# Sums of weight quarters moved from VectorE to GpSimd, with another order of the staging copies and of the last remainders in front of conv_down

## The chip, the cores and the metric

The kernel runs on one core of one Trainium2 chip. The core has five engines that run their own instruction streams and meet at semaphores: TensorE (PE, matrix products), VectorE (DVE), ScalarE (ACT), GpSimd (POOL) and SyncE (SP), which here only issues DMA transfers. The metric is the device time of one execution in microseconds.

## The reference, cut to what matters

One transformer block is followed by a second one on a stream of 512 tokens of width 1024, all in float32. The two places that matter are the two feed-forward parts. The first is a gated unit, the second one has a depthwise convolution of width 3 in front of its gate:

```python
def swiglu(h, w_gate_up, w_down):            # first block, D_FF = 2816
    g, u = jnp.split(h @ w_gate_up, 2, axis=-1)
    return (jax.nn.silu(g) * u) @ w_down

def conv_ffn(h, w_up, conv_w, conv_b, w_down):   # second block, hidden width 2816
    u = causal_depthwise_conv(h @ w_up, conv_w, conv_b)
    gate, up = jnp.split(u, 2, axis=-1)
    return (jax.nn.silu(gate) * up) @ w_down
```

## The kernel before

**Products in three parts.** Every large product keeps float32 accuracy by splitting each operand into a high part (`w_hi`, `a_hi`, rounded) and a remainder (`w_lo`, `a_lo`): `three` issues hi·hi, lo·hi and hi·lo into one accumulator. ScalarE makes the high parts (`split_hi`, `operands_hi`, `sides_hi`), and VectorE the remainders (`split_lo` at L1511, `operands_lo` at L2169, `sides_lo` at L2163); GpSimd does a few of them (`pool_splits`, L811). Weights come in chunks of 128x2048 into two buffers `raw`, with two buffers each of `w_hi` and `w_lo`. A chunk is 48 matrix instructions of 512 columns. A chunk's remainder (semaphore `weights_split`) lets TensorE begin it, and lets SyncE load the chunk after the next.

**The product ffn_up** (22 chunks; the first block's gate and up weights) opens on the two token halves of the stream: VectorE's chain `scale_and_add` (L1574, L1577) and `lo` (L1581) hands TensorE one k-tile at a time, while TensorE is already working on it. After that VectorE's loop `gated` scales each chunk's two tiles (`scaled`, L2017), which frees their PSUM banks (`freed`), multiplies the two halves (L2036) and splits the next weights.

**Sums of quarters.** The last product, conv_down, is done by Winograd's form of Strassen's method with seven products where eight would stand. It needs sums and differences of the four quarters of each of 11 weight pairs of `ffn_w_down_2`. These sums do not depend on the stream, so they are made early, beside ffn_up: SyncE loads the four quarters of a pair into `quarter_set` (`load_quarters`), VectorE makes four sums in place (`sums_of_quarters`, L2045 to L2050, 128x512 each), and SyncE writes the result to DRAM (`store_sums`, `sums_dram`). There is one `quarter_set`, so a pair's load waits until the pair before has been stored. A SyncE wait holds everything behind it, the weight loads among it.

**The end of conv_up and conv_down.** conv_up (22 chunks) runs `convolved` on VectorE: two scaled tiles, four taps for each of two halves (L2217, L2220), and a product with the gate (L2229) whose semaphore `hidden_written` marks the hidden pair as made. conv_down is 22 steps (`STEPS`): steps 0 to 10 have four products (24 matrix instructions of 512 columns, operands 128x2048), steps 11 to 21 have three (18 instructions, operands 128x1536). For each step `sides` makes sums of the hidden activations (L2154 to L2157), `sides_lo` their remainders, `operands_lo` those of the weights; five buffers hold loaded operands, and the buffer of step 4 lies over the arena region in which conv_up's last hidden values are made, so its load waits for the last L2229. At the boundary between steps 10 and 11 ScalarE copies three finished products out of PSUM (`staged`, L1487), because step 11 writes the same banks; TensorE waits for copy n before product n of step 11 (`product_staged`). The order of all this work is written out by hand in each engine's program: an engine executes its instructions strictly in that order.

Lines of the kernel before are used throughout; in the changed file they are 13 higher between the new GpSimd function and the place in `gated` where the old one stood (L1581 becomes L1594, L2017 becomes L2030), and behind that the same or at most two off.

Of the kernel before, what the change touches and what calls it, by code (L numbers as in the profile page):

```python
# [109 lines left out]
def two_blocks_kernel(nc, A, out):  # L110
# [39 lines left out]
    with ctx:  # L150
# [495 lines left out]
        def _(sp):  # L646
# [35 lines left out]
            def load_with_quarters(ch):  # L682
                load_chunk(ch)
                turn = ch.i + ch.o // 2
                if isinstance(turn, int) and turn == 0:
                    return
                if ch.o % 2 == 0:
                    load_quarters(turn - 1)
                else:
                    store_sums(turn - 1)  # L690

            def load_with_last_quarters(ch):
                load_chunk(ch)
                if ch.first_of_gemm:
                    load_quarters(PAIRS_K - 1)
                elif ch.second_of_gemm:
                    store_sums(PAIRS_K - 1)
# [70 lines left out]
        def _(pool):  # L768
# [96 lines left out]
            pool.wait_ge(mask_ready, 3)  # L865
            for _, name, pre in OPENED.values():
                sum_squares(norms[name])
            split_lo(Chunk(G["dil_in"], 0, 6, 0))
            add_residual("ffn_post", y_ffn)
            for k in (4, 6):  # L870
# [70 lines left out]
        def _(act):  # L941
# [549 lines left out]
            for t in STEPS[3:]:  # L1491
                operands_hi(t)
                if t.c + 1 < len(STEPS):
                    sides_hi(STEPS[t.c + 1])
                if t.c == PAIRS_K + 1:
                    staged(1, P1_BANK, staged_1)
                    staged(2, P5_BANK, staged_5)
                    staged(3, P7_BANK, staged_7)
# [3 lines left out]
        def _(dve):  # L1502
# [516 lines left out]
            def gated(ch):  # L2019
                if ch.first_of_gemm:  # L2020
                    dve.wait_ge(norms["ffn_pre"].rstd, 1)
                if not third(ch):
                    split_lo(ch)
                if ch.last_of_gemm:
                    first_rows_lo(0)

                dve.wait_ge(hidden_written, ch.c + (CREDIT - 1))
                scaled(ch, 0, gate_scaled)
                scaled(ch, 1, up_scaled)
                dve.wait_ge(gate_scaled, ch.c + 1)  # L2030
                dve.wait_ge(up_scaled, ch.c + 1)
                dve.sem_inc(freed["dve"], 2)
                if ch.first_of_gemm:
                    split_here(Chunk(G["ffn_up"], 0, 2, 2))
                dve.wait_ge(silu_done, ch.c + 1)
                dve.tensor_tensor(arena[:, ds(ch.c * S, S)], gate_act[:, ch.slot_o, :],  # L2036
                                  up[:, 2 * ch.slot_o + 1, :], ALU.mult).then_inc(hidden_written, 1)
                if ch.o % 2 == 0:
                    sums_of_quarters(ch.i + ch.o // 2)

            def sums_of_quarters(pair):

                b11, b12, b21, b22 = (quarter_set[:, n, :] for n in range(4))
                dve.wait_ge(quarters_loaded, 16 + 32 * pair + 32)
                dve.tensor_tensor(b22, b22, b12, ALU.subtract).then_inc(quarter_sums, 1)  # L2045
                dve.tensor_tensor(b12, b12, b11, ALU.subtract).then_inc(quarter_sums, 1)
                dve.wait_ge(quarter_sums, 4 * pair + 1)
                dve.tensor_tensor(b11, b22, b11, ALU.add).then_inc(quarter_sums, 1)
                dve.wait_ge(quarter_sums, 4 * pair + 3)
                dve.tensor_tensor(b21, b21, b11, ALU.subtract).then_inc(quarter_sums, 1)  # L2050

            def rows_lo(ch, base):
                if not ch.last:
# [130 lines left out]
            def convolved(ch):  # L2184
# [5 lines left out]
                elif ch.last_of_gemm:  # L2190
                    for t in STEPS[0:3]:
                        sides(t)
                    operands_lo(STEPS[0])
                elif not (isinstance(ch.i, int) and ch.c == 2):
                    split_lo(ch)
                for j in range(2):

                    dve.wait_ge(hidden_written, ch.c + (2 * CREDIT + FT - 1))
                    scaled(ch, j, up_scaled)
                    if ch.last_of_gemm and j == 0:  # L2200
                        sides_lo(STEPS[0])
                dve.wait_ge(up_scaled, 2 * ch.c + (2 + FT))
                dve.sem_inc(freed["dve"], 2)
                if ch.last_of_gemm:
                    sides_lo(STEPS[1])
                    operands_lo(STEPS[1])
                for j in range(2):
                    u, src = conv[:, 2 * ch.slot_o + j, :], up[:, 2 * ch.slot_o + j, :]
                    residues = lambda a: a.rearrange("p (r j) -> p r j", r=4)
                    for tap in (1, 2):  # L2210
# [3 lines left out]
                        else:  # L2214
# [5 lines left out]
                        dve.scalar_tensor_tensor(out=u[:, tap * 128:S], in0=src[:, 0:S - tap * 128],  # L2220
                                                 scalar=scalar, in1=u[:, tap * 128:S],
                                                 op0=ALU.mult, op1=ALU.add).then_inc(conv_tap, 1)
                if ch.last_of_gemm:
                    sides_lo(STEPS[2])
                    sides(STEPS[3])
                    operands_lo(STEPS[2])
                dve.wait_ge(conv_tap, 4 * ch.c + 4)
                dve.wait_ge(silu_done, ch.c + (FT + 1))
                dve.tensor_tensor(arena[:, ds(ch.c * S, S)], gate_act[:, ch.slot_o, :],  # L2229
# [3 lines left out]
            dve.sem_inc(hidden_written, CREDIT)  # L2233
            over_chunks(dve, G["conv_up"], convolved, peel=2, tail=1)
            dve.wait_ge(out_copied, KT)
            sides(STEPS[4])
            sides_lo(STEPS[3])
            for t in STEPS[3:]:
                if t.c + 2 < len(STEPS):
                    sides(STEPS[t.c + 2])  # L2240
                operands_lo(t)
                if t.c + 1 < len(STEPS):
                    sides_lo(STEPS[t.c + 1])
                if t.c - PAIRS_K in (1, 3, 4, 6, 7, 9):
# [781 lines left out]
```

## Time and profile before

| | us |
|---|---|
| median of 3 runs | 1476.45 (1476.35 to 1476.5) |
| the profiled execution, as timed | 1478.05 |
| its span in the trace | 1476.1 |
| TensorE busy in the span | 1455.5 |
| VectorE busy | 896.9 |
| ScalarE busy | 616.6 |
| GpSimd busy | 248.0 |

TensorE is busy nearly all the time, so the span is its instructions plus the moments at which it waits or is slowed; the other engines' busy time counts only where TensorE waits for them. The mean granted TensorE clock is 0.994 of the full one. A row of the timeline gives start and duration in microseconds, the engine, the line and the operation with its tiles; in square brackets stands the idle time of the engine before it and what ended it. Matrix instructions overlap: their distance from one start to the next is what they cost.

### The profile page before, as it was taken

To read this page: it belongs to the slowest core of one execution; us is meant where nothing else is said; L and a number is where in the kernel's file an instruction comes from. 1 tells how busy PE (TensorE), PEld (TensorE's weight loads), DVE (VectorE), ACT (ScalarE), POOL (GpSimd) and SP (SyncE) were. 2 spreads that over 40 slices of the span, in tenths; PEclk is the share of its full clock that TensorE was granted. 3 is DMA by queue.
4 is the path that set the end of the run, shared out by engine and by line. 5 is a ranking of instruction groups with operands and counts; after the bars stand their busy time and mean duration, and the time that the engine had idled before them with its cause. 6 is when DMAs were issued, how large, how long until landed. Compare 5 with 4: busy or idle time off the path is not lost.

```text
span 1476.1 us, 21927 instructions
## 1 busy us (share of the span) xinstructions
PE 1455.5 (99%) x8234; PEld 1213.6 (82%) x8234; DVE 896.9 (61%) x1389; ACT 616.6 (42%) x960; POOL 248.0 (17%) x215
## 2 busy tenths in 40 slices
PE   9999999999999899999999999999999999999999
PEld 6888779898899788888888788888888888888877
DVE  6534664566638545545333787737666777677868
ACT  6222775552345222223233542334665433345544
POOL 0200101110020000000000664555422111110200
PEclk9999999999999999999999999999999999999999
DMA  5523104322032766564323123222203333333643
GB/s 176 200 86 107 37 2 143 114 87 86 1 86 86 239 217 199 171 199 171 114 85 101 42 86 105 95 86 86 59 2 86 91 108 85 108 91 114 241 130 121
DMA packets 159250, 164.06 MB, mean 111 GB/s; under 512 B 7356, under 2 KB 134588, under 8 KB 157764
## 3 DMA queue, kind: packets, MB, share of 16 engines
q1 hardware_dynamic: 157268, 159.84, 34.2%
q0 software_dynamic: 848, 3.17, 0.6%
q8 instruction: 51, 0.84, 0.2%
q14 instruction: 27, 0.22, 0.0%
q10 hardware_dynamic: 1056, 0.00, 0.0%
HBM read 149.33 MB, written 13.65 MB: 110 GB/s over the span
## 4 chain that ended last, share of the span: by engine, by line
PE 95%; DVE 3%; DMA 1%; issue 0%; ACT 0%; SPq 0%; DVEq 0%; PEldq 0%; ACTq 0%
PE ps L2258 27%; PE ps L2260 27%; PE ps L2259 27%; PE ps L2695 3%; PE ps L2784 1%; PE ps L2802 1%; PE ps L2885 1%; PE ps L2894 1%; PE ps L2705 1%; PE ps L547 1%; DMA arena<-in_x 0%; DVE w_lo L2169 0%; PE ps L2726 0%; PE ps L2953 0%; PE ps L2954 0%; DMA arena<-in_ffn_w_down 0%
## 5 line engine op out<-in xcount | busy, mean ns | idle before, releaser
L2258 PE MATMUL ps<-a_hi,w_hi 128*128 128x512 f32 (+2 forms) x1576 | 590.0, 374 | 9.1 <-DVE w_lo L1511 3.8
L2260 PE MATMUL ps<-a_hi,w_lo 128*128 128x512 f32 (+2 forms) x1576 | 585.0, 371 | 0.0
L2259 PE MATMUL ps<-a_lo,w_hi 128*128 128x512 f32 (+2 forms) x1576 | 584.8, 371 | 0.0
L2258 PEld LDWEIGHTS ps<-a_hi,w_hi 128*128 128x128 f32 (+1 forms) x1576 | 297.2, 189 | 64.5 <-issue 6.9
L2260 PEld LDWEIGHTS ps<-a_hi,w_lo 128*128 128x128 f32 (+1 forms) x1576 | 297.2, 189 | 52.0
L2259 PEld LDWEIGHTS ps<-a_lo,w_hi 128*128 128x128 f32 (+1 forms) x1576 | 297.4, 189 | 51.5 <-issue 0.7
L949 ACT ACTIVATE w_hi<-raw 128x2048 fp32r<-128x2048 f32 x105 | 200.9, 1913 | 256.5 <-PE ps L2260 251.1
L1511 DVE TENSOR_TENSOR w_lo<-raw,w_hi 128x2048 fp32r<-128x2048 f32 x85 | 194.6, 2289 | 153.3 <-ACT w_hi L949 152.9
L811 POOL TENSOR_TENSOR w_lo<-raw,w_hi 128x2048 fp32r<-128x2048 f32 x22 | 101.4, 4611 | 442.5 <-ACT w_hi L949 414.7
L2017 DVE TENSOR_TENSOR arena<-ps,rstd 128x512 f32<-128x512 f32 x88 | 59.9, 688 | 140.4 <-PE ps L2260 135.4
L2258 PE MATMUL ps<-w_hi,a_hi 128*128 128x512 f32 x346 | 136.8, 395 | 5.6 <-DVE w_lo L2169 4.2
L2260 PE MATMUL ps<-w_hi,a_lo 128*128 128x512 f32 x346 | 135.8, 392 | 0.0
L2259 PE MATMUL ps<-w_lo,a_hi 128*128 128x512 f32 x346 | 135.7, 392 | 0.0
L2111 DVE RECIPROCAL rstd<-std 128x512 f32<-128x512 f32 x24 | 80.5, 3353 | 26.3 <-ACT std L1362 26.3
L2258 PEld LDWEIGHTS ps<-w_hi,a_hi 128*128 128x128 f32 x346 | 65.6, 190 | 21.2 <-issue 5.5
L1475 ACT ACTIVATE arena<-arena,vec 128x512 f32<-128x512 f32 x44 | 35.5, 815 | 104.2 <-DVE arena L2017 104.2
L2260 PEld LDWEIGHTS ps<-w_hi,a_lo 128*128 128x128 f32 x346 | 65.5, 189 | 13.9
L2259 PEld LDWEIGHTS ps<-w_lo,a_hi 128*128 128x128 f32 x346 | 65.7, 190 | 13.4
L933 POOL TENSOR_TENSOR arena<-arena 128x256 f32<-128x256 f32 x11 | 32.6, 2960 | 207.4 <-DVE arena L2229 207.4
L1304 ACT ACTIVATE arena<-arena 128x512 f32<-128x512 f32 x22 | 13.9, 632 | 101.0 <-DVE arena L2017 101.0
L2220 DVE SCALAR_TENSOR_TENSOR arena<-arena,vec 128x384 f32<-128x384 f32 x88 | 48.0, 546 | 0.0
L2695 PEld LDWEIGHTS ps<-arena,work 128*64 128x64 f32 x1120 | 36.1, 137 | 12.9 <-issue 10.1
(279 smaller groups left out, 1541.5 us busy)
## 6 DMA issues: line engine op xcount, KB each, us to landing
raw<-in_w_gate_up SPq DMA_DIRECT2D x44, 512.0 KB, 5.1
raw<-in_ffn_w_up SPq DMA_DIRECT2D x44, 512.0 KB, 4.6
raw<-in_attn_w_in SPq DMA_DIRECT2D x36, 512.0 KB, 4.5
raw<-in_w_in SPq DMA_DIRECT2D x24, 512.0 KB, 4.7
arena<-in_ffn_w_down SPq DMA_DIRECT2D x24, 512.0 KB, 5.9
sums_dram<-arena SPq DMA_DIRECT2D x11, 1024.0 KB, 4.2
raw<-in_w_down SPq DMA_DIRECT2D x22, 512.0 KB, 4.2
raw<-in_w_mem_kv SPq DMA_DIRECT2D x16, 512.0 KB, 4.4
```

The source lines that it names most:

```text
L811: pool.tensor_tensor(w_lo[:, ch.next_slot, :], raw[:, ch.next_slot, :], w_hi[:, ch.next_slot, :].bitcast(F), ALU.subtract).then_inc(weight ...
L933: pool.tensor_tensor(a21, a21, a22, ALU.add).then_inc(basis_made, 1)
L949: act.activation(w_hi[:, ch.next_slot, :], raw[:, ch.next_slot, :], ACT.Copy).then_inc(weights_hi, 1)
L1475: act.activation(conv[:, 2 * ch.slot_o + j, :], up[:, 2 * ch.slot_o + j, :], ACT.Identity, bias=vcol("conv_b", ch.c + j * FT), scale=vcol( ...
L1511: dve.tensor_tensor(w_lo[:, ch.next_slot, :], raw[:, ch.next_slot, :], w_hi[:, ch.next_slot, :].bitcast(F), ALU.subtract).then_inc(weights ...
L2017: dve.tensor_tensor(up[:, 2 * ch.slot_o + j, :], ps[:, bank, :], rstd[:, :], ALU.mult).then_inc(signal, 1)
L2111: dve.reciprocal(rstd[:, :], std[:, :]).then_inc(dil_rstd, 1)
L2220: dve.scalar_tensor_tensor(out=u[:, tap * 128:S], in0=src[:, 0:S - tap * 128], scalar=scalar, in1=u[:, tap * 128:S], op0=ALU.mult, op1=ALU ...
L2258: pe.matmul(dst, s_hi, m_hi, start=start, stop=False, skip_group_check=across)
L2259: pe.matmul(dst, s_hi, m_lo, start=False, stop=False, skip_group_check=across)
L2260: return pe.matmul(dst, s_lo, m_hi, start=False, stop=stop, skip_group_check=across)
L2695: last = pe.matmul(dst[c, :], stationary[:, c], moving, start=start, stop=stop, skip_group_check=True)
```

## The change

The four sums of each pair are made on GpSimd, in one list of 11 pairs behind its sums of squares, and no longer on VectorE. SyncE stores a pair and loads the next one together, behind the load of every second ffn_up chunk, one pair later than before. In the last conv_up chunk VectorE makes the remainders of steps 0 and 1 and the sums of steps 3 and 4 earlier, and splits the operands of step 2 between the two convolution halves. ScalarE makes the staged copies one step earlier in its list.

```diff
             def load_with_quarters(ch):
                 load_chunk(ch)
                 turn = ch.i + ch.o // 2
-                if isinstance(turn, int) and turn == 0:
+                if ch.o % 2 or isinstance(turn, int) and turn == 0:
                     return
-                if ch.o % 2 == 0:
-                    load_quarters(turn - 1)
-                else:
-                    store_sums(turn - 1)
+                if not isinstance(turn, int) or turn > 1:
+                    store_sums(turn - 2)
+                load_quarters(turn - 1)
 
             def load_with_last_quarters(ch):
                 load_chunk(ch)
                 if ch.first_of_gemm:
+                    store_sums(PAIRS_K - 2)
                     load_quarters(PAIRS_K - 1)
...
                 sum_squares(norms[name])
+            def sums_of_quarters(pair):
+                b11, b12, b21, b22 = (quarter_set[:, n, :] for n in range(4))
+                pool.wait_ge(quarters_loaded, 16 + 32 * pair + 32)
+                pool.tensor_tensor(b22, b22, b12, ALU.subtract).then_inc(quarter_sums, 1)
+                pool.tensor_tensor(b12, b12, b11, ALU.subtract).then_inc(quarter_sums, 1)
+                pool.wait_ge(quarter_sums, 4 * pair + 1)
+                pool.tensor_tensor(b11, b22, b11, ALU.add).then_inc(quarter_sums, 1)
+                pool.wait_ge(quarter_sums, 4 * pair + 3)
+                pool.tensor_tensor(b21, b21, b11, ALU.subtract).then_inc(quarter_sums, 1)
+            for pair in range(PAIRS_K):
+                sums_of_quarters(pair)
             split_lo(Chunk(G["dil_in"], 0, 6, 0))
...
                     sides_hi(STEPS[t.c + 1])
-                if t.c == PAIRS_K + 1:
+                if t.c == PAIRS_K:
                     staged(1, P1_BANK, staged_1)
...
-                if ch.o % 2 == 0:
-                    sums_of_quarters(ch.i + ch.o // 2)
...
                     operands_lo(STEPS[0])
+                    sides_lo(STEPS[0])
+                    sides_lo(STEPS[1])
+                    sides(STEPS[3])
...
                     scaled(ch, j, up_scaled)
-                    if ch.last_of_gemm and j == 0:
-                        sides_lo(STEPS[0])
...
                 if ch.last_of_gemm:
-                    sides_lo(STEPS[1])
                     operands_lo(STEPS[1])
+                    sides_lo(STEPS[2])
+                    sides(STEPS[4])
...
-                if ch.last_of_gemm:
-                    sides_lo(STEPS[2])
-                    sides(STEPS[3])
-                    operands_lo(STEPS[2])
+                    if ch.last_of_gemm and j == 0:
+                        operands_lo(STEPS[2])
...
             dve.wait_ge(out_copied, KT)
-            sides(STEPS[4])
             sides_lo(STEPS[3])
             for t in STEPS[3:]:
-                if t.c + 2 < len(STEPS):
+                if 3 < t.c < len(STEPS) - 2:
                     sides(STEPS[t.c + 2])
                 operands_lo(t)
+                if t.c == 3:
+                    sides(STEPS[5])
```

SyncE's list at the fourth and fifth ffn_up chunk (`raw` takes weight chunks; L680 is `store_sums`, the next wait for `sums_stored` begins `load_quarters`), as a piece of the difference:

```order
-L680 DMA sums_dram<-arena 128x2048 [waits quarter_sums]
-L95 UNCONDITIONAL_BRANCH
-L95 ISA
-L667 ISA [waits weights_split]
-L667 DMA raw<-in_w_gate_up 128x8x128
-L667 ISA
-L667 DMA raw<-in_w_gate_up 128x8x128
+L95 UNCONDITIONAL_BRANCH
+L95 ISA
+L667 ISA [waits weights_split]
+L667 DMA raw<-in_w_gate_up 128x8x128
+L667 ISA
+L667 DMA raw<-in_w_gate_up 128x8x128
+L679 ISA
+L680 ISA [waits quarter_sums]
+L680 DMA sums_dram<-arena 128x2048
```

The store of the first pair, with its wait for the sums, stood ahead of the fifth chunk's load and now stands behind it.

VectorE's list in the last conv_up chunk, before, from the operands of step 0 to the first tap:

```order
L2169 TENSOR_TENSOR w_lo<-raw,w_hi 128x2048 [waits weights_hi]
L2017 TENSOR_TENSOR arena<-ps,rstd 128x512 [waits tile_done,hidden_written]
L2163 TENSOR_TENSOR a_lo<-work,a_hi 128x512 [waits hidden_hi]
L2163 TENSOR_TENSOR a_lo<-arena,a_hi 128x512 [waits hidden_hi]
L2017 TENSOR_TENSOR arena<-ps,rstd 128x512 [waits tile_done,hidden_written]
L2163 TENSOR_TENSOR a_lo<-work,a_hi 128x512 [waits up_scaled,hidden_hi]
L2163 TENSOR_TENSOR a_lo<-arena,a_hi 128x512 [waits hidden_hi]
L2169 TENSOR_TENSOR w_lo<-raw,w_hi 128x2048 [waits weights_hi]
L2217 SCALAR_TENSOR_TENSOR arena<-arena,vec 128x127 [waits conv_base]
```

And the same stretch now:

```order
L2169 TENSOR_TENSOR w_lo<-raw,w_hi 128x2048 [waits weights_hi]
L2163 TENSOR_TENSOR a_lo<-work,a_hi 128x512 [waits hidden_hi]
L2163 TENSOR_TENSOR a_lo<-arena,a_hi 128x512 [waits hidden_hi]
L2163 TENSOR_TENSOR a_lo<-work,a_hi 128x512 [waits hidden_hi]
L2163 TENSOR_TENSOR a_lo<-arena,a_hi 128x512 [waits hidden_hi]
L2154 TENSOR_TENSOR work<-arena 128x256 [waits basis_made,hidden_split]
L2155 TENSOR_TENSOR work<-arena 128x256
L2030 TENSOR_TENSOR arena<-ps,rstd 128x512 [waits tile_done,hidden_written] x2
L2169 TENSOR_TENSOR w_lo<-raw,w_hi 128x2048 [waits up_scaled,weights_hi]
L2163 TENSOR_TENSOR a_lo<-work,a_hi 128x512 [waits hidden_hi]
L2163 TENSOR_TENSOR a_lo<-arena,a_hi 128x512 [waits hidden_hi]
```

Four remainders of the sides (steps 0 and 1) went ahead of the wait for the chunk's tiles, which the scaling has (L2017 before, L2030 now).

ScalarE's list at the boundary of the two halves of conv_down, before: operands (L1456) of steps 11, 12 and 13, each with the sides of the step behind it, and the staged copies:

```order
L1456 ACTIVATE w_hi<-raw 128x1536 [waits tile_done,raw_loaded_1]
L1447 ACTIVATE a_hi<-arena 128x512 [waits basis_made,tile_done]
L1447 ACTIVATE a_hi<-work 128x256 [waits side_sums]
L1456 ACTIVATE w_hi<-x_t 128x1536 [waits tile_done,rows_loaded_0]
L1447 ACTIVATE a_hi<-arena 128x512 [waits basis_made,tile_done]
L1447 ACTIVATE a_hi<-work 128x256 [waits side_sums]
L1487 ACTIVATE arena<-ps 128x1024 [waits down_done_2] x3
L1456 ACTIVATE w_hi<-x_t 128x1536 [waits tile_done,rows_loaded_1]
```

And now:

```order
L1469 ACTIVATE w_hi<-raw 128x1536 [waits tile_done,raw_loaded_1]
L1460 ACTIVATE a_hi<-arena 128x512 [waits basis_made,tile_done]
L1460 ACTIVATE a_hi<-work 128x256 [waits side_sums]
L1500 ACTIVATE arena<-ps 128x1024 [waits down_done_2] x3
L1469 ACTIVATE w_hi<-x_t 128x1536 [waits tile_done,rows_loaded_0]
L1460 ACTIVATE a_hi<-arena 128x512 [waits basis_made,tile_done]
L1460 ACTIVATE a_hi<-work 128x256 [waits side_sums]
```

The copies stood behind the operands of step 12, which wait (`tile_done`) for the end of step 10; now they stand ahead of them.

## Rows read from the trace of the kernel before

**Rows 1.** The page: span, and busy time with its share, by engine.

```profile
span 1476.1 us, 21927 instructions
PE 1455.5 (99%) x8234; PEld 1213.6 (82%) x8234; DVE 896.9 (61%) x1389; ACT 616.6 (42%) x960; POOL 248.0 (17%) x215
```

**Rows 2.** Waits of TensorE: total us, times, longest us.

```profile
PE ps L2258 <- DVE w_lo L2169: 4.2, 2, 3.6
PE ps L2258 <- DVE w_lo L1511: 3.8, 1, 3.8
PE ps L2258 <- DVE a_lo L2163: 1.4, 1, 1.4
```

**Rows 3.** Timeline of TensorE in ffn_up, third to fifth chunk.

```profile
481.85 0.39 PE L2260 MATMUL ps<-a_hi,w_lo 128*128 128x512 f32 x1
...
497.96 0.49 PE L2258 MATMUL ps<-a_hi,w_hi 128*128 128x512 f32 x1 [3.79 <-DVE w_lo L1511]
...
505.15 0.39 PE L2258 MATMUL ps<-a_hi,w_hi 128*128 128x512 f32 x1
```

**Rows 4.** Stretches: us, busy by engine, PEclk, DMA share, GB/s.

```profile
452.00:452.50 0.50, 0.50 (x7) 0.50 (x6) 0.50 (x1) 0.00 (x0) 0.00 (x0) 1.00 0.02 8
498.00:504.00 6.00, 6.00 (x19) 4.80 (x20) 4.00 (x4) 2.43 (x2) 0.00 (x0) 0.72 1.02 305
504.00:690.00 186.00, 186.00 (x822) 154.01 (x821) 94.09 (x104) 44.44 (x35) 0.00 (x0) 1.00 0.59 191
```

**Rows 5.** Timeline of VectorE in ffn_up, first to fifth chunk.

```profile
479.01 0.69 DVE L2045 TENSOR_TENSOR arena<-arena 128x512 f32<-128x512 f32 x1
...
481.54 1.28 DVE L2017 TENSOR_TENSOR arena<-ps,rstd 128x512 f32<-128x512 f32 x2
...
492.99 0.69 DVE L2045 TENSOR_TENSOR arena<-arena 128x512 f32<-128x512 f32 x1 [7.31 <-DMA arena<-in_ffn_w_down]
...
495.53 2.29 DVE L1511 TENSOR_TENSOR w_lo<-raw,w_hi 128x2048 fp32r<-128x2048 f32 x1
```

**Rows 6.** Timeline of GpSimd and VectorE at the opening of ffn_up.

```profile
441.55 3.46 POOL L844 TENSOR_TENSOR work<-work 128x256 f32<-128x256 f32 x2 [3.99 <-ACT work L1005]
...
443.44 0.96 DVE L1581 SCALAR_TENSOR_TENSOR a_lo<-x_t,vec,a_hi 128x256 fp32r<-128x256 f32 x1
```

**Rows 7.** Line L863 (GpSimd): count, ns min/median/max, first and last start.

```profile
L863 POOL TENSOR_TENSOR x_t<-x_t,arena x6: 1281/1731/1744, 825.7 to 833.8; 128x512 f32<-128x512 f32 x6
```

**Rows 8.** Timeline of VectorE and TensorE in the second half of ffn_up's opening.

```profile
460.26 0.47 DVE L1581 SCALAR_TENSOR_TENSOR a_lo<-x_t,vec,a_hi 128x256 fp32r<-128x256 f32 x1
...
461.45 0.47 DVE L1581 SCALAR_TENSOR_TENSOR a_lo<-x_t,vec,a_hi 128x256 fp32r<-128x256 f32 x1
...
461.98 0.38 PE L2258 MATMUL ps<-a_hi,w_hi 128*128 128x256 f32 x1
```

**Rows 9.** Timeline, from the last conv_up chunk to step 4 of conv_down.

```profile
1358.77 0.39 PE L2260 MATMUL ps<-a_hi,w_lo 128*128 128x512 f32 x1
...
1359.25 1.91 ACT L1456 ACTIVATE w_hi<-raw 128x2048 fp32r<-128x2048 f32 x1 [3.50 <-PE ps L2260]
...
1362.43 2.29 DVE L2169 TENSOR_TENSOR w_lo<-raw,w_hi 128x2048 fp32r<-128x2048 f32 x1
...
1372.13 0.68 DVE L2229 TENSOR_TENSOR arena<-arena 128x512 f32<-128x512 f32 x1
...
1378.89 1.92 ACT L1456 ACTIVATE w_hi<-arena 128x2048 fp32r<-128x2048 f32 x1 [4.13 <-DMA arena<-sums_dram]
...
1383.36 0.40 PE L2258 MATMUL ps<-w_hi,a_hi 128*128 128x512 f32 x1
```

**Rows 10.** Timeline of TensorE and ScalarE around step 11 of conv_down.

```profile
1421.23 0.39 PE L2260 MATMUL ps<-w_hi,a_lo 128*128 128x512 f32 x1
...
1424.02 2.83 ACT L1487 ACTIVATE arena<-ps 128x1024 f32<-128x1024 f32 x3
...
1431.91 0.39 PE L2258 MATMUL ps<-w_hi,a_hi 128*128 128x512 f32 x1
```

More of the change, by code:

```diff
@@ L2037, in gated @@
                                   up[:, 2 * ch.slot_o + 1, :], ALU.mult).then_inc(hidden_written, 1)
-                if ch.o % 2 == 0:
-                    sums_of_quarters(ch.i + ch.o // 2)
[L2041 to L2050, printed above, removed]
             def rows_lo(ch, base):
```

## The prediction

> **What bounds the kernel now.** I read the page first: TensorE is busy for 1455.5 of 1476.1 us [rows 1], so nothing but its own waits can be won, 20.6 us in all. The other engines have room; work moved between them is worth what it does to those waits. So the second view is TensorE's waits by what ended them [rows 2]: 3.8 us once on a weight remainder of L1511 (ffn_up), 4.2 us in two waits on remainders of L2169 and 1.4 us on L2163 (conv_down). Third I read the timeline around each, because a wait costs more than its length: matrix instructions are one pitch apart, and the pitch shows what was lost. At full speed it is 0.2268 us (step 4 of conv_down begins at 1383.36, and the 167th instruction after that starts at 1421.23 [rows 9, 10]).
>
> In ffn_up the 73rd instruction after 481.85 starts at 505.15 [rows 3]. That is 23.30 us where 73 x 0.2268 = 16.56 would do: 6.74 us lost. It is the wait that ends at 497.96, a smaller one at the chunk before, and the instructions behind the long wait, which run while the granted clock averages 0.72 over 6 us [rows 4]: part of them at the 1.2 GHz level, after TensorE had stood still for about 3.8 us, the rest at 2.4. At the middle of conv_down the 19th instruction after 1421.23 starts at 1431.91 [rows 10]: 10.68 for 4.31, 6.37 us lost, again a wait of 3.6 us [rows 2] and a slow stretch behind it. At the front of conv_down step 4 should start 97 pitches after 1358.77 (one, and four steps of 24), at 1380.77, and starts at 1383.36 [rows 9]: 2.59 us lost. These three places are where the change acts.
>
> **ffn_up, the sums leave VectorE.** Before, VectorE makes the first pair's sums from 479.01 to 481.54, and only then scales the second chunk, which frees the banks that TensorE wants at 482.1. Then it waits 7.31 us for the second pair's quarters, sums from 492.99 to 495.53, and only then makes the remainder on which TensorE waits until 497.96 [rows 3, 5]. The quarters were late through SyncE's order: their load stands behind the store of the first sums, and the fifth chunk's weights stand behind that store too. Without the sums VectorE scales the second chunk at 479.0, done by 480.4, 1.7 us early. The fifth chunk's load no longer stands behind a store, so it goes out as soon as its buffer is free, over 10 us earlier; its remainder needs ScalarE's high part, which can start when the third chunk is done (482.1), and 1.9 + 2.3 us later, at about 487, it is there, while TensorE wants it at 481.85 + 49 pitches = 493.0. All 6.74 us go, and what is late next has 1.7 us of slack.
>
> **What GpSimd's sums cost.** The trace has the operation (128x512, two float32 operands in SBUF): 1.28 us at best, 1.73 in company [rows 7]. Four per pair are 5.1 to 6.9 us in a period of two chunks (21.8 us), off the path, and VectorE is busy 94 of 186 us there [rows 4]. But the first pair comes at a bad place. Its quarters land near 452.4, when the transfers cease (8 GB/s in the next half microsecond [rows 4]), and then VectorE is in the second half of ffn_up's opening, where it hands over one k-tile per 1.19 us (L1581 at 460.26 and 461.45), and TensorE takes the seventh at 461.98, 0.06 us after it is made at 461.92 [rows 8]. There is no slack. Does GpSimd hold VectorE up? One row says so: the L1581 at 443.44, begun while GpSimd's two sums of 441.55 to 445.01 ran, took 0.96 instead of 0.47 [rows 6, 8]. So the two exclude each other where both have two SBUF inputs; L1574 and L1577, which take one from PSUM, are not concerned. The round of 1.19 becomes 1.28 + 0.47 = 1.75 for each sum that meets an L1581. The first sum fits beside L1574 and L1577; three meet one: 3 x 0.56 = 1.7 us, all of it TensorE's. Ends: 0 (the sums always slip between), and 4 x 1.28 = 5.1 (VectorE waits for all of every sum). I take 1.7, next to 0.49 a meeting in the only row.
>
> The Trainium skill ("SBUF — State Buffer", section "Who interferes with whom") has a rule that speaks against this change: an instruction of VectorE with two SBUF inputs and one of GpSimd that reads SBUF share a port pair, the first to issue keeps it for its whole length, and the other stands still. The row at 443.44 agrees in kind; by the rule's whole length the three meetings would come to about 2.1 us in place of 1.7, and the forecast to 0.4 us more.
>
> Later pairs meet a remainder of L1511 and delay it by 1.28 at most, and it has some 5 us. SyncE now waits for a store to land between it and the next load; the odd chunk's load behind that has about 10 us to spare. I cost these at nothing; if that cover went, each pair would pay its excess.
>
> **The front of conv_down.** Two waits are aimed at: on the sides' remainders of step 0 (1.4 us) and on the weight remainder of step 2 (0.6 of the 4.2) [rows 2], with their edges the 2.59 us. The first goes: remainders of steps 0 and 1 now stand ahead of the chunk's scaling and their high parts are long made. The second goes as well: step 2's operands stand between the taps, due at 1369.9 and made by about 1369.2. But the next thing is late: step 4. Its operands are loaded into the place of conv_up's hidden values, after the last L2229 at 1372.13; they land at 1378.89 and TensorE starts at 1383.36, 11.23 us after L2229 began [rows 9]. How much earlier is L2229? From the operands of step 1 (1362.43) to L2229 VectorE works without a gap for 9.70 us, and in the new order the same pieces lie between (the sums of step 4 for those of step 3). They can begin when ScalarE has made the high part, 1359.25 + 1.91 = 1361.16, not 1362.43 [rows 9]; L2229 moves to about 1371.0, with 0.1 because it now follows a tap directly. So step 4 starts at 1371.0 + 11.23 = 1382.2, and TensorE, ready at 1380.8, waits 1.4 us in a new place. Gain 1.1 us. Bounds: 0 (if the landing is later) and 2.6 (if it is not what holds).
>
> **The middle of conv_down.** Step 11 needs the first staged copy. ScalarE begins the three copies at 1424.02, behind the operands of step 12, which can't start before step 10 has ended; TensorE resumes at the end of the first one, near 1425.0 [rows 10]. The profile names the remainder of step 12 as what ended the wait [rows 2], since it ends within 0.1 us of that; by the code step 11 doesn't need it. Now the copies come one step earlier. A step lasts 24 x 0.2268 = 5.44 us; ScalarE's own work in it is about 2.4 (an estimate: 1.91 x 1536/2048 for the operands [rows 9], under 1 for the sides), and the copies are 2.83 [rows 10], 5.2 together; the third product, whose copy is last, is done 18 pitches into the step, 4.1, plus 0.95 for its copy: 5.0. So all copies are there when step 10 ends, the wait goes and the slow clock with it. What stays is a drain: TensorE waits for step 10's last product before it signals and goes on; an instruction lasts 0.39 against a pitch of 0.227 [rows 10], with the semaphore some 0.3 us (estimate). Gain 6.1, at worst 4.6 if the copies are still 1.5 us late.
>
> **The sum.** -6.74 + 1.7 - 1.1 - 6.1 = -12.2 us. The profiled execution took 1478.05, 1.95 more than its span of 1476.1; it becomes 1465.8. It lay 1.6 us above the median of the runs, 1476.45, so the median becomes 1464.2, 0.8% faster.
>
> **Rivals.**
> *GpSimd costs the opening nothing* (its sums slip between): 1462.5. For it: L1574 and L1577 fill two thirds of a round and take one input from PSUM. Against it: the row at 443.44, and a chain without slack. 14%.
> *The opening pays the upper end*, 5.1 for 1.7, and the clock falls once, the 1.2 GHz stretch costing 1.75 as behind 497.96 (7.19 us for 24 pitches, 5.44 [rows 3]): 1469.4. Against it: four sums spread over several rounds leave no long stand. 10%.
> *The middle of conv_down keeps its wait*, because the remainder of step 12 was what held it, as the profile names: 1464.2 + 6.1 = 1470.3. Against it: the code, and ScalarE's copies ending at the same instant. 9%.
> *Step 4 isn't late*, since its load lands sooner once alone: 1462.8. For it: nothing in the rows, since the same later loads follow. 8%.
> *Slower: GpSimd starves in ffn_up.* Its sums wait behind VectorE's; SyncE, which waits for them, loads the odd chunks late, and TensorE waits once a pair. It decides from sums that take over 20 us a pair, and makes the kernel slower from 12.2 / 9 = 1.4 us of lateness in each of nine pairs; 3 us each would give 1491. Against it: VectorE stands still for 92 of 186 us there [rows 4], against 8.5 pairs x 5.1 = 43 needed. 3%.
>
> **How the numbers follow.** The forecast has 54%, its own range 1462.9 to 1466.5 (the copies' drain, the port's price from 1.2 to 3, step 4 by half a microsecond). With the rivals' 44%, and 2% that I have not thought of, I take 1461 to 1469.5: that holds the forecast, the two better cases and most of the dear opening, and leaves out the kept wait and the slower case. What a measurement of this kernel can tell from no change is about 0.2%, 3 us: all cases but the last two percentages lie beyond that on the fast side. Faster 0.94, the same 0.03, slower 0.03.
>
> **What would show it.** Right: no TensorE wait on L1524 (now the line of the weight remainders) in ffn_up; four GpSimd rows of 1.3 to 1.8 us per pair; L1594 rows (L1581 before) near 0.9 to 1.0 us between 454 and 459 and a wait of TensorE on them of 1 to 2 us in all; in conv_down no wait before steps 0, 2 and 11, one of about 1.4 us before step 4, and a granted clock of 1.00 throughout. Wrong: a wait behind 1421 as long as before, waits in every ffn_up pair, or no lengthened L1594.

## The result, and the profile after

The changed kernel takes 1464.78 us (median of 4 runs, 1464.6 to 1465.14), the kernel before 1476.4 beside it (1474.17 to 1476.5): the ratio is 0.9925, 95% interval 0.9908 to 0.9942. The forecast was 1464.2, with a range of 1461.0 to 1469.5. Its profiled execution took 1464.6 us, that of before 1478.05.

The head of the page after (span; busy time, share and instructions of each engine) and TensorE's waits in conv_down, ffn_up and its opening, against [rows 1, 2]: the waits on the weight remainder of ffn_up and on L2163 are gone, and of the 4.2 us on L2169 0.9 are left.

```profile
span 1462.8 us, 21913 instructions
...
PE 1449.7 (99%) x8234; PEld 1208.2 (83%) x8234; DVE 880.6 (60%) x1345; ACT 616.5 (42%) x960; POOL 303.6 (21%) x259
...
PE ps L2259 <- DVE w_lo L2169: 0.9, 1, 0.9
PE ps L2259 <- DVE a_lo L1594: 0.4, 2, 0.2
...
PE ps L2259 <- PE ps L2261: 0.3, 1, 0.3
```

**ffn_up.** Two stretches of the changed kernel (busy time and count of each engine, granted clock, DMA share, GB/s). From 480 to 504, where before 6.74 us were lost [rows 3, 4], TensorE is busy for 24.00 of 24.00 us at a granted clock of 1.00. The second stretch is the middle of conv_down.

```profile
480.00:504.00 24.00, 24.00 (x107) 19.87 (x107) 13.29 (x13) 6.32 (x6) 7.48 (x4) 1.00 0.67 217
...
1408.00:1424.00 16.00, 15.70 (x69) 12.69 (x68) 11.02 (x16) 10.77 (x13) 0.00 (x0) 1.00 0.53 162
```

GpSimd's sums, first pair and second (timeline: start, duration, engine and line, operation, idle time before and what ended it):

```profile
451.96 1.97 POOL L872 TENSOR_TENSOR arena<-arena 128x512 f32<-128x512 f32 x1 [6.97 <-DMA arena<-in_ffn_w_down]
453.89 1.30 POOL L873 TENSOR_TENSOR arena<-arena 128x512 f32<-128x512 f32 x1
455.15 1.48 POOL L875 TENSOR_TENSOR arena<-arena 128x512 f32<-128x512 f32 x1
456.70 1.36 POOL L877 TENSOR_TENSOR arena<-arena 128x512 f32<-128x512 f32 x1
...
482.75 1.30 POOL L872 TENSOR_TENSOR arena<-arena 128x512 f32<-128x512 f32 x1 [24.69 <-DMA arena<-in_ffn_w_down]
...
487.08 3.22 POOL L877 TENSOR_TENSOR arena<-arena 128x512 f32<-128x512 f32 x1
```

The last row is a sum that met VectorE's remainder of 2048 elements and waited for it; nothing waits for the sum. Beside this pair VectorE is held up as well (L2049 takes 1.59 us for 0.69, the remainder L1524 3.37 for 2.28), but TensorE does not wait for it, as the prediction had it. In the opening it does. VectorE's L1594 (L1581 before) beside the first pair, and TensorE behind it:

```profile
454.29 1.18 DVE L1594 SCALAR_TENSOR_TENSOR a_lo<-x_t,vec,a_hi 128x256 fp32r<-128x256 f32 x1
456.19 0.72 DVE L1594 SCALAR_TENSOR_TENSOR a_lo<-x_t,vec,a_hi 128x256 fp32r<-128x256 f32 x1
457.62 0.72 DVE L1594 SCALAR_TENSOR_TENSOR a_lo<-x_t,vec,a_hi 128x256 fp32r<-128x256 f32 x1
459.06 0.47 DVE L1594 SCALAR_TENSOR_TENSOR a_lo<-x_t,vec,a_hi 128x256 fp32r<-128x256 f32 x1
...
461.97 0.38 PE L2259 MATMUL ps<-a_hi,w_hi 128*128 128x256 f32 x1 [0.21 <-DVE a_lo L1594]
```

Three meetings, as forecast, but they cost 0.71, 0.25 and 0.25 us, 1.2 in all and not 1.7. In each of them L1594 ends 0.28 us behind the end of the sum that it met (455.47 behind 455.19, 456.91 behind 456.63, 458.34 behind 458.06).

**The front of conv_down.** GpSimd's basis operations for the last pair, VectorE, ScalarE and TensorE from the last hidden values (L2229) on; to be read against [rows 9]:

```profile
1365.70 1.13 POOL L946 TENSOR_TENSOR arena<-arena 128x256 f32<-128x256 f32 x1 [28.63 <-DVE arena L2229]
1366.91 1.06 POOL L948 TENSOR_TENSOR arena<-arena 128x256 f32<-128x256 f32 x1
```

```profile
1364.93 0.69 DVE L2229 TENSOR_TENSOR arena<-arena 128x512 f32<-128x512 f32 x1
1365.54 0.68 DVE L2163 TENSOR_TENSOR a_lo<-work,a_hi 128x512 fp32r<-128x512 f32 x1
1366.15 1.23 DVE L2163 TENSOR_TENSOR a_lo<-arena,a_hi 128x512 fp32r<-128x512 f32 x1
1367.30 2.82 DVE L2169 TENSOR_TENSOR w_lo<-x_t,w_hi 128x2048 fp32r<-128x2048 f32 x1
...
1373.14 2.29 DVE L2169 TENSOR_TENSOR w_lo<-arena,w_hi 128x2048 fp32r<-128x2048 f32 x1 [0.48 <-ACT w_hi L1469]
```

```profile
1352.69 0.39 PE L2261 MATMUL ps<-a_hi,w_lo 128*128 128x512 f32 x1
...
1369.01 0.39 PE L2261 MATMUL ps<-w_hi,a_lo 128*128 128x512 f32 x1
1370.27 0.47 PE L2259 MATMUL ps<-w_hi,a_hi 128*128 128x512 f32 x1 [0.87 <-DVE w_lo L2169]
...
1375.83 0.39 PE L2259 MATMUL ps<-w_hi,a_hi 128*128 128x512 f32 x1
```

The second L2163 took 1.23 us where the first took 0.68, and step 3's remainder 2.82 where step 4's took 2.29: 1.1 us together. So TensorE waits before step 3 (1369.01 to 1370.27), a place that the prediction did not name, and step 4 starts at 1375.83 without a wait. From the last instruction of conv_up to step 4 it is 23.14 us, before 24.59 [rows 9]: 1.45 us gained.

**The middle of conv_down.** ScalarE's three copies and TensorE at the end of step 10, against [rows 10]:

```profile
1410.94 2.83 ACT L1500 ACTIVATE arena<-ps 128x1024 f32<-128x1024 f32 x3
```

```profile
1413.68 0.39 PE L2261 MATMUL ps<-w_hi,a_lo 128*128 128x512 f32 x1
1414.37 0.47 PE L2259 MATMUL ps<-w_hi,a_hi 128*128 128x512 f32 x1 [0.30 <-PE ps L2261]
1414.68 0.39 PE L2260 MATMUL ps<-w_lo,a_hi 128*128 128x512 f32 x1
```

The copies are all made when step 10 ends. The drain is left: 0.69 and then 0.31 us from start to start where two pitches of 0.227 would do, 0.54 lost; no slow clock follows.

The places sum to -6.74 + 1.20 - 1.45 - 5.83 = -12.8 us; the spans differ by 13.3. The rest lies where no edit acts: behind a wait at 825 the trace of before has a dozen instructions 0.43 us apart, and the trace after has none. From the first instruction behind that wait to the 120th after it are 32.70 us before and 32.10 after; a second trace of the kernel before has 32.04.

### The profile page after: what moved, and what is told of

Its sections match the earlier page's. It is cut to its first block, busy times and chain, and to the rows that moved or that the text cites. A ratio compares the mean times of both kernels' runs of the same rounds, so it can differ in the third digit from the quotient of the medians.

```text
span 1462.8 us, 21913 instructions
## 1 busy us (share of the span) xinstructions
PE 1449.7 (99%) x8234; PEld 1208.2 (83%) x8234; DVE 880.6 (60%) x1345; ACT 616.5 (42%) x960; POOL 303.6 (21%) x259
## 4 chain that ended last, share of the span: by engine, by line
PE 94%; DVE 3%; POOL 1%; ACT 1%; DMA 0%; issue 0%; SPq 0%; DVEq 0%; ACTq 0%; POOLq 0%
PE ps L2259 27%; PE ps L2261 27%; PE ps L2260 27%; PE ps L2696 3%; PE ps L2785 1%; PE ps L2803 1%; PE ps L2886 1%; PE ps L2895 1%; PE ps L2706 1%; PE ps L547 1%; POOL x_t L863 1%; DVE w_lo L2169 1%; DMA arena<-in_x 0%; DVE a_lo L1594 0%; PE ps L2727 0%
## 5 line engine op out<-in xcount | busy, mean ns | idle before, releaser
L1524 DVE TENSOR_TENSOR w_lo<-raw,w_hi 128x2048 fp32r<-128x2048 f32 x85 | 196.6, 2313 | 153.3 <-ACT w_hi L962 152.9
L2030 DVE TENSOR_TENSOR arena<-ps,rstd 128x512 f32<-128x512 f32 x88 | 60.0, 688 | 157.7 <-PE ps L2261 152.6
L2260 PEld LDWEIGHTS ps<-w_lo,a_hi 128*128 128x128 f32 x346 | 65.0, 188 | 13.3
L946 POOL TENSOR_TENSOR arena<-arena 128x256 f32<-128x256 f32 x11 | 26.5, 2408 | 206.4 <-DVE arena L2229 206.4
L872 POOL TENSOR_TENSOR arena<-arena 128x512 f32<-128x512 f32 x11 | 14.9, 1351 | 173.5 <-DMA arena<-in_ffn_w_down 173.5
```

Source lines behind the costliest of these rows:

```text
L946: pool.tensor_tensor(a21, a21, a22, ALU.add).then_inc(basis_made, 1)
L1524: dve.tensor_tensor(w_lo[:, ch.next_slot, :], raw[:, ch.next_slot, :], w_hi[:, ch.next_slot, :].bitcast(F), ALU.subtract).then_inc(weights ...
L2030: dve.tensor_tensor(up[:, 2 * ch.slot_o + j, :], ps[:, bank, :], rstd[:, :], ALU.mult).then_inc(signal, 1)
L2260: pe.matmul(dst, s_hi, m_lo, start=False, stop=False, skip_group_check=across)
```

## The experiments

**The three parts alone.** Each kernel is the one before with one part of the change: the sums with SyncE's order; `t.c == PAIRS_K` for the staged copies; VectorE's order at the front of conv_down.

> The sums of quarters on GpSimd with SyncE's new order, and nothing of conv_down. My theory: the 6.74 us of stalls in ffn_up go and the opening pays about 1.2 us, as in the trace of the changed kernel, so the time falls by 5.5 us from that of the kernel before, to about 1470.9 (from 1476.4). The rival that GpSimd's sums cost the opening nothing and the lost time lies elsewhere: 1469.7. The rival that the sums only pay together with the new order in conv_down: no gain, 1476.

> Only the three staged copies one step earlier. My theory: the wait before step 11 and the slow clock behind it go, all but a drain of about 0.5 us: 1476.4 - 5.8 = 1470.6. The rival on record, that the remainder of step 12 held step 11: no gain, 1476.4.

> Only VectorE's new order at the front of conv_down. My theory: the front gains 1.5 us and not 2.6, because GpSimd's two basis operations of the last pair now run beside VectorE's remainders for step 3 and TensorE waits about 1 us before step 3; 1476.4 - 1.5 = 1474.9, with L2163 and L2169 of step 3 lengthened by about 0.5 us each. The rival that this collision comes only from the changed rest of the kernel: no wait before step 3, a gain of 2.6, 1473.8. By the prediction (step 4's load is late): a wait of 1.4 us before step 4 and none before step 3.

Measured beside 1477.22 for the kernel before (16 runs): 1470.83 (ratio 0.9963, 0.9949 to 0.9976), 1471.67 (0.9967, 0.9955 to 0.998) and 1475.63 (0.9993, 0.9984 to 1.0002: not told from no change by itself, but its trace speaks). By the medians the parts are worth 6.4, 5.6 and 1.6 us, 13.5 together, where the whole change measured 11.6 and, run once more on another chip, 12.5 (below). The parts together thus gave 1 to 2 us more than the whole. One reason is visible: the trace of the sums alone (an execution of 1469.44; the median is 1470.83) has no slow clock behind the wait before step 11, a place on which its edit does not act and which is worth 2.6 us in the trace of the kernel before. That the parts act separately is shown to within these 2 us and no closer. In the trace of the front alone GpSimd's two operations stand at 1370.88 and 1372.08, and TensorE goes from 1374.18 to 1375.45 before step 3, as in the whole change. The collision belongs to VectorE's new order.

**The slow clock behind the long waits.** The prediction counted the slow stretches behind the waits before chunk five and step 11 as part of the gain. Here is the stretch around step 11 in four traces, of the kernel before, the same once more, the front alone and the sums alone; in all four TensorE stands still for 3.93 or 3.94 us from start to start, in the last one partly ahead of the stretch shown:

```profile
1418.00:1434.00 16.00, 12.45 (x44) 9.74 (x44) 7.30 (x10) 7.46 (x10) 0.00 (x0) 0.79 0.33 108
```

```profile
1418.00:1434.00 16.00, 12.45 (x43) 9.72 (x42) 7.15 (x10) 7.36 (x9) 0.00 (x0) 0.79 0.31 101
```

```profile
1418.00:1434.00 16.00, 12.45 (x49) 9.79 (x48) 8.00 (x12) 8.07 (x10) 0.00 (x0) 0.89 0.37 104
```

```profile
1415.31 0.39 PE L2260 MATMUL ps<-w_hi,a_lo 128*128 128x512 f32 x1
1419.25 0.47 PE L2258 MATMUL ps<-w_hi,a_hi 128*128 128x512 f32 x1 [3.55 <-DVE w_lo L2169]
...
1419.78 0.39 PE L2260 MATMUL ps<-w_hi,a_lo 128*128 128x512 f32 x1
...
1418.00:1434.00 16.00, 14.75 (x65) 12.28 (x66) 11.31 (x15) 9.72 (x13) 0.00 (x0) 1.00 0.43 138
```

Behind the same wait 12, 13, 8 and 0 instructions start 0.43 us apart, that is 2.6, 2.7, 1.6 and 0 us more than at the full pitch.

> The kernel before once more, unedited, for a second trace. My theory, that the slow clock behind its two long waits is no part of the waits and comes in some executions only: both waits (4.17 and 3.94 us from start to start) stand as they did, and the number of matrix instructions with a pitch of 0.43 us behind them differs from the first trace, by 0.2 us each; the time lies between 1473.4 and 1479.7. The rival, that the clock falls after every such wait alike: the same stretches, within 0.3 us.

It took 1477.54 us, with 7 and 13 slow instructions where the first trace has 7 and 12: for this trace the rival was right, and only the two partial kernels show that the fall at step 11 can be shorter or stay away. In ffn_up all four traces that keep the wait have 7. What decides at step 11 stays open.

**The price in the opening.** One kernel takes the meetings away, one adds four. (In this and the later kernels the added lines shift the numbers by up to five: L1594 is L1595 in late_pair and L1598 in more_sums.)

```
+           pool.wait_ge(norms["ffn_pre"].rstd, 1)          # late_pair
            for pair in range(PAIRS_K):
...
                pool.wait_ge(quarter_sums, 4 * pair + 3)        # more_sums
+               if pair == 0:
+                   for n in range(4):
+                       pool.tensor_tensor(b21, b21, b11, ALU.subtract).then_inc(const_step, 1)
+                       pool.wait_ge(const_step, 8 + n)
```

> The changed kernel, with GpSimd's first pair of sums held back until the scale of ffn_up is there (about 13 us behind the opening). My theory, that the sums took the port from L1594 in the opening: every L1594 takes 0.47 us again, the three waits of TensorE at 460 to 463 go, and the time falls by 1.2 us to about 1463.6 (from 1464.8). The rival, that the opening is late for another reason (the landing of the quarters, the transfers): no change, 1464.8. If the second pair's quarters or the remainder of L1524 come late by it, the wait shows there, up to 1.3 us.

> The changed kernel with four more subtractions of the same size on GpSimd in the first pair (its quarter b21 loses b11 five times in place of once, so the values are other). They run on through the opening. If a meeting costs what the steady rows showed, 0.25 us, the four cost 1.0 us more: 1465.8. If it costs the prediction's 0.56 (round of 1.28 + 0.47 in place of 1.19): 2.2 us more, 1467.0. If the sums slip between and the opening was late for another reason: no change, 1464.8.

late_pair: 1464.04 us (1463.81 to 1465.23; 0.9918, 0.9905 to 0.9932). Every L1594 in the opening takes 0.47 or 0.48 us again and the waits at 460 to 463 are gone; but about half of it comes back at 482, since the remainder now meets the sums and delays the second chunk's scaling:

```profile
476.48 3.25 DVE L1525 TENSOR_TENSOR w_lo<-raw,w_hi 128x2048 fp32r<-128x2048 f32 x1 [0.21 <-DVE arena L2031]
...
482.11 0.39 PE L2262 MATMUL ps<-a_hi,w_lo 128*128 128x512 f32 x1
482.81 0.47 PE L2260 MATMUL ps<-a_hi,w_hi 128*128 128x512 f32 x1 [0.31 <-DVEq L2046]
```

more_sums: 1465.92 us (1465.46 to 1466.51; 0.9918, 0.9904 to 0.9931), 0.7 above the changed kernel on the same chip (1465.21, below). In the traces TensorE goes on behind the opening at 473.79 where that execution of the changed kernel has 472.80, that is 0.99 us for four meetings, the 0.25 each of the first theory; 0.4 of it comes back at step 4, where the changed kernel waits in that execution and this one does not. Its trace gives the price of a meeting in a steady row:

```profile
456.88 5.65 POOL L879 TENSOR_TENSOR arena<-arena 128x512 f32<-128x512 f32 x4
462.61 1.35 POOL L881 TENSOR_TENSOR arena<-arena 128x512 f32<-128x512 f32 x1
...
459.23 0.72 DVE L1598 SCALAR_TENSOR_TENSOR a_lo<-x_t,vec,a_hi 128x256 fp32r<-128x256 f32 x1
460.67 0.71 DVE L1598 SCALAR_TENSOR_TENSOR a_lo<-x_t,vec,a_hi 128x256 fp32r<-128x256 f32 x1
```

The round is 460.67 - 459.23 = 1.44 us, 0.25 more than 1.19, and not the 1.75 that 1.28 + 0.47 make. Of L1594's 0.47 us at most about 0.15 (1.44 - 1.28) are time in which GpSimd's operation can't run.

**The new wait before step 3, and what is behind it.**

```
             for t in STEPS[:PAIRS_K]:
+                if t.c == PAIRS_K - 1:
+                    pool.wait_ge(weights_split, TOTAL + CREDIT + 5)
                 basis(t)
```

> The changed kernel, with GpSimd's two basis operations of the last pair held back until the weight remainder of step 4 is made. My theory: they held VectorE up by 1.1 us before step 3, so that wait goes; but step 4's operands, ready near 1375.4 in the changed kernel, are then wanted about 1 us earlier, so a wait of 0.6 to 0.9 us comes before step 4, where the prediction had put one, and the net is only 0.2 to 0.5 us: about 1464.4. The rival, that step 4's remainder was delayed by the same collision: the whole 1.0 us, 1463.8. The rival that the basis operations had no part in the wait before step 3: the wait stays, 1464.8.

1464.88 us (1464.84 to 1465.42; 0.9912, 0.9897 to 0.9928), beside the changed kernel once more:

> The changed kernel once more, unedited, beside the three others on one chip: 1464.8, and the places of its trace as before.

1465.21 us (1464.87 to 1465.43; 0.9913, 0.99 to 0.9927), with its places as before and 0.25 us of waiting before step 4 as well. With the basis operations late, step 3's remainder takes 2.29 us and step 3 follows without a wait; then comes the wait that the prediction had put before step 4:

```profile
1366.83 2.29 DVE L2171 TENSOR_TENSOR w_lo<-x_t,w_hi 128x2048 fp32r<-128x2048 f32 x1
...
1371.34 1.92 ACT L1471 ACTIVATE w_hi<-arena 128x2048 fp32r<-128x2048 f32 x1 [4.26 <-DMA arena<-sums_dram]
...
1374.58 0.39 PE L2263 MATMUL ps<-w_hi,a_lo 128*128 128x512 f32 x1
1375.73 0.47 PE L2261 MATMUL ps<-w_hi,a_hi 128*128 128x512 f32 x1 [0.76 <-DVE w_lo L2171]
```

So both hold: GpSimd's operations made the wait before step 3, and step 4's load is due just behind it. Taking the first away alone gains little: step 4 starts at 1375.73, against 1375.83 and 1376.31 in the two traces of the changed kernel.

**A faster version, in three tries.** All hold back the basis operations as above and put TensorE's wait for step 10's end behind the first product of step 11:

```
+                        if t.c == PAIRS_K and n == 0:
+                            pe.wait_ge(product_done, 4)
+                            pe.sem_inc(tile_done, 1)
...
-                    elif t.first:
-                        pe.wait_ge(product_done, 4)
-                        pe.sem_inc(tile_done, 1)
```

The first also has late_pair's wait and `STEPS[:4] + STEPS[5:6] + STEPS[4:5] + STEPS[6:]` as SyncE's order:

> The changed kernel with four edits: the first pair of sums after the opening (-1.2), the last basis operations after step 4's remainder (-1.0 at step 3), SyncE loading the operands of step 5 ahead of those of step 4 so that step 4's load no longer shares the transfers with it (no new wait before step 4), and TensorE's wait for the end of step 10 put behind the first product of step 11 (-0.4). My theory: 1464.8 - 2.6 = 1462.2. If the load of step 4 is late all the same, 0.8 less gained: 1463.0. If the wait behind step 10 only moves to the next instruction: 1462.6.

1466.47 us (1463.28 to 1467.78; 0.9917, 0.9902 to 0.9932): the drain behind step 10 is gone, but step 4's operands were 7.31 us from issue (1366.22) to ScalarE's start (1373.53), and TensorE waited longer than ever there:

```profile
1375.06 0.39 PE L2264 MATMUL ps<-w_hi,a_lo 128*128 128x512 f32 x1
1377.91 0.47 PE L2262 MATMUL ps<-w_hi,a_hi 128*128 128x512 f32 x1 [2.46 <-DVE w_lo L2172]
```

Besides, from 822 to 828 a dozen instructions are 0.43 us apart, which the changed kernel's traces have not (by the 120th instruction 32.72 us for 32.10, so 0.6 us); late_pair's trace has them too (32.52).

The second holds the later loads until step 4's has landed (`sp.wait_ge(LANDED[t.buffer], t.landed)` behind it), and GpSimd's first pair waits for `up_scaled` at 2:

> The changed kernel with the last basis operations after step 4's remainder, TensorE's wait for step 10's end behind the first product of step 11, step 5's operands loaded ahead of step 4's, and two things new: SyncE holds the loads of steps 6 and later until step 4's operands have landed, and GpSimd's first pair of sums waits for the scaling of the second chunk (481 us) and not for the scale (475 us). My theory: step 4's landing was late because the loads of steps 6 and 7 shared the transfers; alone it lands some 4.5 us after its issue, near 1370.5, its remainder is made near 1374.8 and the wait before step 4 is under 0.3 us; the opening gives 1.2 and no wait comes at 482; 1464.8 - 1.2 - 0.9 - 0.4 = 1462.3. The rival that the landing of step 4 is slow by itself (6 us): a wait of 0.9 us or more stays before step 4, 1463.2 or more. The rival that the first pair's sums are now too late for SyncE: a wait on L1524 near 493 or 504.

1464.13 us (1463.44 to 1464.59; 0.9912, 0.9899 to 0.9926). With nothing issued behind it the load still took 5.7 us, ScalarE began at 1371.45 and TensorE waited 0.90 us before step 4: the rival was right. The changed kernel's 5.5 us was a good one of the range 5.5 to 7.3 seen in these traces. A wait of 0.2 us came at 504, and from 822 to 827 a dozen instructions 0.43 us apart behind waits that every trace has there, which the changed kernel's trace has not (32.66 us by the 120th instruction).

The third leaves SyncE's order, moves `sides(STEPS[4])` from ahead of the taps to behind step 3's remainder, and lets GpSimd's first pair wait for `hidden_written` at CREDIT + 1:

> The changed kernel with SyncE's order left as it is and four edits: the last basis operations after step 4's remainder; the sums of step 4's sides moved from ahead of the last taps to behind step 3's remainder, so that conv_up's last hidden values, and with them step 4's load, come 0.7 us earlier; TensorE's wait for step 10's end behind the first product of step 11; GpSimd's first pair of sums behind the first chunk's hidden values (479 us). My theory: step 4's load takes 5.7 to 6.3 us whatever shares with it, so only an earlier start helps: the wait before step 4 shrinks from 1.06 to about 0.4 us, the one before step 3 stays away, no wait at 482, 493 or 504: 1464.1 - 0.7 - 0.3 = 1463.1. The rival that the shared transfers of steps 5 to 7 lengthen step 4's load by a microsecond: the wait before step 4 stays near 1.1 and the time near 1463.8.

1462.8 us (1462.36 to 1463.77; 0.9907, 0.9891 to 0.9924), 2.0 below the changed kernel's first median and 2.4 below its second: of the kernels run here it is the fastest. TensorE is busy throughout the opening and the middle:

```profile
450.00:470.00 20.00, 20.00 (x163) 19.69 (x162) 18.79 (x34) 10.06 (x17) 0.00 (x0) 1.00 0.27 77
480.00:504.00 24.00, 24.00 (x107) 19.65 (x106) 11.95 (x11) 5.09 (x5) 9.54 (x8) 1.00 0.62 208
...
1406.00:1424.00 18.00, 18.00 (x81) 14.92 (x80) 13.09 (x18) 11.99 (x15) 0.00 (x0) 1.00 0.55 172
```

The wait before step 4 did not shrink (1373.19 to 1374.56). Against the end of step 3 the last hidden values came only 0.3 us earlier than in the second try (at 1363.33, 9.86 us ahead, against 1365.00 and 9.55), and the load took 6.1 us from 1364.05. The rival was right about this wait and not about the time; that the shared transfers lengthened the load is not shown. What the version has over the changed kernel in the traces is the opening (TensorE from 446.21 to 809.41, 363.20 us, now from 445.99 to 808.20, 362.21) and the drain of 0.5. The two profiled executions differ by 1.7 us, and these two places with the 0.2 us ahead of 446, where no edit acts, make it up; a wait of the same size has only moved from step 3 to step 4. The 2.0 to 2.4 us of the medians come from different groups of runs.

## Why the prediction was right, step by step

- *ffn_up's stalls, -6.74:* right. No wait is left there, the granted clock is 1.00, and the sums alone gave 6.4 us net in the medians.
- *The opening, +1.7:* the mechanism was right (late_pair takes it away), the term mis-sized: 1.2. The step that failed is "The round of 1.19 becomes 1.28 + 0.47 = 1.75": the recorded durations of two operations that exclude each other can't simply be added. L1594, 0.47 us alone, ends 0.28 us behind the sum that it met, so 0.19 of it had passed beside the sum; with all of its 0.47 behind each sum the three meetings would have cost 1.8. The Trainium skill ("SBUF — State Buffer", section "Summary: rules for kernel authors") has the second to issue stand still until the first has finished. The trace agrees: no L1594 ended before the sum that it met. For the 2.1 us that the prediction took from this rule it gives no working. The trace of before could have shown the size: beside the sums of [rows 7] L1626, 0.75 us at best, comes once in 1.69 us, and not once in 1.28 + 0.75 = 2.03.

```profile
829.79 1.17 DVE L1626 SCALAR_TENSOR_TENSOR a_lo<-x_t,vec,a_hi 128x512 fp32r<-128x512 f32 x1
...
831.48 1.17 DVE L1626 SCALAR_TENSOR_TENSOR a_lo<-x_t,vec,a_hi 128x512 fp32r<-128x512 f32 x1
```

- *The front of conv_down, -1.1:* -1.45 in the first trace, but by another way. L2229 came 1.1 us earlier, as worked out (12.24 us behind the last conv_up instruction for 13.36). The failed step is "TensorE, ready at 1380.8, waits 1.4 us in a new place": nothing was taken to be late before step 4. I left out that the last hidden values also release GpSimd's basis operations, which before waited behind VectorE and now get in between its two L2163. In the trace before the first of them took 7.14 us, to 0.6 us behind the last of eleven operations of VectorE without a gap (L2155, 1379.02 to 1379.44), and VectorE lost nothing:

```profile
1372.89 7.14 POOL L933 TENSOR_TENSOR arena<-arena 128x256 f32<-128x256 f32 x1 [29.74 <-DVE arena L2229]
```

  VectorE's operations follow each other without a gap in both traces, so why GpSimd gets in at once in one and waits for 6 us in the other stays open. Step 4's lateness was real and stood behind the new wait, as late_basis shows.
- *The middle of conv_down, -6.1:* -5.8 in the profiled executions; the drain was 0.54 and not 0.3. That the copies and not step 12's remainder held step 11 is shown by middle_only. Of the 6.37 us lost before, 2.6 were the slow clock. Both traces of the kernel before have it (2.6 and 2.7), but the two partial kernels with the same wait have 1.6 and 0: I counted it in full as part of the wait.
- *The sum:* -12.2 forecast, -11.6 and -12.5 in two sets of medians. That 1464.2 and 1464.78 lie so near is in part luck. For the profiled execution, on whose trace the terms were worked out, 1465.8 was forecast and 1464.6 measured: the errors of the terms (-0.5, -0.35, +0.3) add up to -0.55, and the slow clock at 825, in no term, to another -0.6. Then 1.6 was taken off because that execution of before lay 1.6 above its median; the one after lies 0.2 below its own.

## What to carry to other kernels

When work moves to GpSimd, look for the two-input SBUF operations of VectorE that it meets, and ask who begins first: in the opening a meeting cost the later one the rest of the earlier one's time, less 0.19 us, so the side with slack should be the one that comes late. A wait taken away can uncover the next one close behind it, as here before step 4; list all that the same event releases, on every engine, before pricing what is late next. A stall that is followed by a slow clock is worth its own length; the slow stretch behind it may be shorter or absent in another run, as it was at step 11.

## What the runs showed of the hardware

- A stall of 3.9 us before step 11 left TensorE's granted clock at 1.00 in one trace and cost up to 13 instructions at 0.43 us in others; the one in ffn_up was followed by 7 in all four traces. Over all groups of runs the kernel before ranges from 1473.4 to 1479.7 us and the changed one, which has neither stall, from 1464.6 to 1465.4; that the stalls make the spread is not shown, since the first of the faster versions, without them, ranges from 1463.3 to 1467.8.
- A load of 1 MB in three transfers took 5.5 to 7.3 us from issue to first use over the thirteen traces, and 5.7 us with no transfer issued behind it.
- GpSimd's 128x256 operation took 0.74 us with nothing in its way (1380.11 in the trace of before), 1.1 where it got in between two of VectorE's two-input operations, and 7.14 where it waited behind eleven of them that followed each other without a gap. Where the two met at 128x512 and 128x2048, the later one ended 0.13 to 0.15 us less than its own length behind the earlier one: in late_pair the remainder, 2.29 us alone, ends at 479.73, 2.15 behind the sum that ends at 477.58.
